# Nineteen of twenty-two gate and up pairs of a feed-forward layer on half-size weight blocks, fourteen of them by seven block products

### What is the reference?

```python
def conv_ffn(h, prev, w_gate, w_up, conv_w, conv_b, w_down):
    g = h @ w_gate
    u = h @ w_up
    l = g.shape[1]
    gp = jnp.concatenate([prev.astype(g.dtype), g], axis=1)
    gc = conv_b
    for i in range(CONV_W):
        gc = gc + conv_w[i] * gp[:, i:i + l]
    y = (jax.nn.gelu(gc) * u) @ w_down
    return y, gp[:, -(CONV_W - 1):]
...
hp = hp + mp @ w_out[l]
fp, cvp = conv_ffn(rms_norm(hp, norm_ffn[l]), zero_conv, w_gate[l], w_up[l], conv_w[l], conv_b[l], w_down[l])
hp = hp + fp
```

### What was edited?

Tiles 0 to 2 of each layer stay as they were (now unrolled). For the other 19 the frames are normalised once in fp32 (`XN`), and treated as a 2 by 2 matrix of blocks (`b11` to `b22`: upper or lower four feature tiles by first or second half of the frames). The weights of a pair are a 2 by 2 matrix as well: `a11`, `a12` the two halves of up and `a21`, `a22` the two halves of gate, each 128 x 512. Five tiles (3, 4, 10, 16 and 21) are done with eight block products. Fourteen are done with seven, by the scheme of Winograd and Strassen: four sums of weight blocks (`s1` to `s4`), four sums of frame blocks (`t1` to `t4`, made once a layer), and sums of the products behind them. Every block product is four feature tiles by three split terms, 12 matmuls of 320 columns, so a pair is 96 matmuls or 84. Split weight blocks lie in a ring of five slots. The raw pair is double buffered (`RAW`, `RAW2`). The gate and up loops of ScalarE, VectorE and TensorE are unrolled in the program.

```diff
-UNITS_PER_FFN_HALF = 2 * FF_HALF + 2 * KT
-UNITS = FFN_UNIT + FFN_HALVES * UNITS_PER_FFN_HALF
+PLAIN = 3
+DOWN_UNIT = FFN_UNIT + 2 * PLAIN
+UNITS = DOWN_UNIT + 2 * KT * FFN_HALVES
 SLOT_USES = UNITS // 2
+QUARTER = KT // 2 * P
+DIRECT = (3, 4, 10, 16, 21)
+DIRECT_BLOCKS = ("a21", "a22", "a11", "a12")
+PRODUCTS = ("a11", "s2", "s1", "s3", "a12", "a22", "s4")
+MOVING = {"a11": "b11", "s2": "t2", "s1": "t1", "s3": "t3", "a12": "b21", "a22": "t4", "s4": "b22"}
+BLOCK_SUMS = ("s1", "s2", "s3", "s4")
+FRAME_STEPS = tuple(range(KT)) + ("t1", "t3", "t2", "t4")
+FRAME_PARTS = ("b11", "b12", "b21", "b22", "t1", "t3", "t2", "t4")
+RING = 5
+RING_START = (1, 4)
+
+
+def blocks_of(t):
+    return DIRECT_BLOCKS if t in DIRECT else PRODUCTS
+
+
+RUNS = [(range(PLAIN, FF_HALF)), range(FF_HALF, FF_TILES)]
+RUN_BLOCKS = [[(t, b) for t in run for b in blocks_of(t)] for run in RUNS]
+LAYER_BLOCKS = [k for run in RUN_BLOCKS for k in run]
+FOLDED_TILES = [t for t in range(PLAIN, FF_TILES) if t not in DIRECT]
...
+        def block_slot(t, name):
+
+            q = ring_slot(t, name)
+            if q == RING - 1:
+                return EXH[:, :], EXL[:, :]
+            cols = slice(QUARTER * (q % 2), QUARTER * (q % 2 + 1))
+            return WH[:, q // 2, cols], WL[:, q // 2, cols]
+
...
+                def block_round(t, name):
+
+                    if name[0] == "a":
+                        act.wait_ge(quarters_loaded[t % 2], quarters_count(l, t))
+                    else:
+                        act.wait_ge(sum_done, sum_count(l, t, name))
+                    g, q, h = run_index(t, name), ring_slot(t, name), t // FF_HALF
+                    if g >= RING:
+                        act.wait_ge(block_used, block_count(l, t, name) - RING)
+                    elif q < RING - 1:
+                        n = (DOWN_UNIT, KT - 1) if h else (FFN_UNIT, PLAIN - 1)
+                        product_wait(act, l, n[0] + q // 2, n[1])
+                    elif h:
+                        act.wait_ge(block_used, slot_left(l, 0, (q,)))
+                    nc.scalar.activation(block_slot(t, name)[0], block_source(t, name), ACT.Copy).then_inc(block_hi, 1)
...
+                def take_first(t):
+
+                    act.wait_ge(block_used, block_count(l, t, "a11"))
+                    act.wait_ge(folded, 4 * folded_before(l, t))
+                    act.wait_ge(up_copied, CREDIT + l * FF_TILES + PLAIN)
+                    nc.scalar.activation(RS[:, 0:HALF], block_bank("a11"), ACT.Copy).then_inc(first_taken, 1)
...
+                    for t in range(FF_HALF if h else PLAIN + 1, FF_HALF * (h + 1)):
+                        last, inner = t == FF_HALF * (h + 1) - 1, t != FF_HALF
+                        direct = t in DIRECT
+                        ahead = (None,) * 4 if last else blocks_of(t + 1)[0:4]
+                        if not direct:
+                            block_round(t, "a12")
+                            block_round(t, "a22")
+                            take_first(t)
+                        if inner:
+                            gelu(t - 1)
+                        if not direct:
+                            block_round(t, "s4")
+                        if not last:
+                            block_round(t + 1, ahead[0])
+                        if inner:
+                            y_round(t - 1)
+                        if not last:
+                            block_round(t + 1, ahead[1])
+                        if direct:
+                            take_gate_rows(t)
+                            tap(t)
+                        if last:
+                            gelu(t)
+                            down_round(0, h, 0)
+                        else:
+                            block_round(t + 1, ahead[2])
+                            block_round(t + 1, ahead[3])
+                        if direct:
+                            take_up_rows(t)
+                        else:
+                            tap(t)
+                        if last:
+                            down_round(1, h, 0)
+                            y_round(t)
...
+                def block_sum(t, name):
+
+                    a = {"s1": ("a21", "a22", ALU.add), "s2": ("s1", "a11", ALU.subtract),
+                         "s3": ("a11", "a21", ALU.subtract), "s4": ("a12", "s2", ALU.subtract)}[name]
+                    dve.wait_ge(quarters_loaded[t % 2], quarters_count(l, t))
...
+                    nc.vector.tensor_tensor(block_source(t, name), block_source(t, a[0]), block_source(t, a[1]), a[2])\
+                        .then_inc(sum_done, 1)
+
+                def block_rest(t, name):
+
+                    dve.wait_ge(block_hi, block_count(l, t, name))
+                    high, low = block_slot(t, name)
+                    nc.vector.tensor_tensor(low, block_source(t, name), high.bitcast(F32), ALU.subtract)\
+                        .then_inc(block_lo, 1)
+
+                def scale_frames(k):
+
+                    nc.vector.scalar_tensor_tensor(out=XN[:, k, :], in0=X[:, k, :],
+                                                   scalar=GAIN[:, bass.ds(l, 1), 1, k], in1=RS[:, :],
+                                                   op0=ALU.mult, op1=ALU.mult).then_inc(frame_step, 1)
+
+                def frame_sum(name):
+
+                    a, b = {"t1": ("b12", "b11"), "t3": ("b22", "b12"), "t2": ("b22", "t1"), "t4": ("b21", "t2")}[name]
+                    dve.wait_ge(frame_step, frame_count(l, {"t2": "t1", "t4": "t2"}.get(name, KT - 1), FRAME_STEPS))
+                    nc.vector.tensor_tensor(frame_source(name), frame_source(a), frame_source(b), ALU.subtract)\
+                        .then_inc(frame_step, 1)
...
+                def take_second(t):
+
+                    dve.wait_ge(block_used, block_count(l, t, "s2"))
+                    dve.wait_ge(first_taken, folded_before(l, t) + 1)
+                    dve.wait_ge(up_copied, CREDIT + l * FF_TILES + t)
+                    nc.vector.tensor_tensor(RS[:, HALF:], block_bank("s2"), RS[:, 0:HALF], ALU.add).then_inc(folded, 1)
+
+                def take_third(t):
+
+                    i = folded_before(l, t)
+                    dve.wait_ge(block_used, block_count(l, t, "s3"))
+                    dve.wait_ge(gate_copied, CREDIT + 2 * (l * FF_TILES + t))
+                    dve.wait_ge(folded, 4 * i + 1)
+                    nc.vector.tensor_tensor(U3[:, :], block_bank("s3"), RS[:, HALF:], ALU.add).then_inc(folded, 1)
+
+                def take_gate_second(t):
+
+                    gate_free(t)
+                    dve.wait_ge(folded, 4 * folded_before(l, t) + 2)
+                    for out, a, b in zip(gate_rows(1), gate_parts(1, block_bank("s1")), gate_parts(1, U3[:, :])):
+                        last = nc.vector.tensor_tensor(out, a, b, ALU.add)
+                    last.then_inc(gate_copied, 1)
+                    nc.vector.tensor_tensor(RS[:, HALF:], block_bank("s1"), RS[:, HALF:], ALU.add).then_inc(folded, 1)
+
+                def take_up_first(t):
+
+                    dve.wait_ge(block_used, block_count(l, t, "a12"))
+                    dve.wait_ge(product_done, CREDIT + 2 * (l * FF_TILES + t))
+                    nc.vector.tensor_tensor(UT[:, 0:HALF], block_bank("a12"), RS[:, 0:HALF], ALU.add).then_inc(folded, 1)
+
+                def take_gate_first(t):
+
+                    dve.wait_ge(block_used, block_count(l, t, "a22"))
+                    for out, a, b in zip(gate_rows(0), gate_parts(0, block_bank("a22")), gate_parts(0, U3[:, :])):
+                        last = nc.vector.tensor_tensor(out, a, b, ALU.add)
+                    last.then_inc(gate_copied, 1)
+
+                def take_up_second(t):
+
+                    dve.wait_ge(block_used, block_count(l, t, "s4"))
+                    dve.wait_ge(folded, 4 * folded_before(l, t) + 3)
+                    nc.vector.tensor_tensor(UT[:, HALF:], block_bank("s4"), RS[:, HALF:], ALU.add)\
+                        .then_inc(up_copied, 1)
+
...
+                rstd_ready.wait(dve, l, "ffn")
+                dve.wait_ge(pads_zeroed, l + 1)
+                lo(l, FFN_UNIT + 2, 0)
+                take_gate(0)
+                scale_frames(0)
+                scale_frames(1)
+                convolve(0)
+                lo(l, FFN_UNIT + 3, 0)
+                take_up(0)
+                for k in range(2, 6):
+                    scale_frames(k)
+                frame_rest("b11")
+                lo(l, FFN_UNIT + 2, 1)
+                take_gate(1)
+                scale_frames(6)
+                scale_frames(7)
+                y_rest(0)
+                convolve(1)
+                frame_rest("b12")
+                lo(l, FFN_UNIT + 3, 1)
+                take_up(1)
+                frame_rest("b21")
+                y_rest(1)
+                take_gate(2)
+                frame_rest("b22")
+                block_rest(PLAIN, "a21")
+                convolve(2)
+                frame_sum("t1")
+                take_up(2)
```

(248 more changed lines are left out.)

192 lines of the change are left out of this document (132 added, 60 removed).

### What does the profiler show before the change?

How to read it: one execution, slowest core, us unless ns; L and a number is a source line. 1 busy time by engine, 2 the same in 40 slices (tenths; PEclk the granted TensorE clock), 3 DMA queues, 4 the chain that set the end, 5 groups by cost and what they waited for, 6 DMA issues and landing times.

```text
span 1593.2 us, 27513 instructions
## 1 busy us (share of the span) xinstructions
PE 1569.8 (99%) x10810; PEld 1495.8 (94%) x10810; DVE 780.4 (49%) x1022; ACT 564.3 (35%) x888; POOL 390.2 (24%) x437
## 2 busy tenths in 40 slices
PE   9999999999999999999999999999999999999997
PEld 6899879999999999999988997799999999999997
DVE  3324786664453245553422258857554522555522
ACT  4332266245552123332222323643455411333312
POOL 3370020432221012212306402115222200221223
PEclk9999999999999999999999999999999999999998
DMA  5321253223322222222233213612233322232222
GB/s 200 125 75 54 93 186 140 85 93 105 121 94 99 81 104 100 99 67 78 74 108 114 86 47 139 232 56 71 99 125 105 101 87 89 97 127 79 65 73 93
DMA packets 44414, 161.99 MB, mean 102 GB/s; under 512 B 5792, under 2 KB 8256, under 8 KB 43264
## 3 DMA queue, kind: packets, MB, share of 16 engines
q1 hardware_dynamic: 39680, 129.70, 25.0%
q0 software_dynamic: 2464, 28.26, 4.4%
q10 hardware_dynamic: 2208, 3.15, 0.5%
HBM read 149.08 MB, written 30.88 MB: 113 GB/s over the span
## 4 chain that ended last, share of the span: by engine, by line
PE 89%; DVE 5%; ACT 2%; issue 2%; POOL 1%; DMA 0%; POOLq 0%; DVEq 0%; ACTq 0%; SPq 0%
PE PSUM L1490 62%; PE PSUM L1540 13%; PE PSUM L1565 6%; PE PSUM L1466 4%; DVE RS L987 1%; PE PSUM L1780 1%; PE PSUM L1718 1%; PE PSUM L1556 0%; PE PSUM L1713 0%; ACT WH L728 0%; DMA CAK<-ca_kt 0%; ACT PS L799 0%; DVE XNL L1357 0%; POOL YT L691 0%; DVE CT L1395 0%
## 5 line engine op out<-in xcount | busy, mean ns | idle before, releaser
L982 DVE TENSOR_TENSOR WL<-RAW,WH 128x1024 fp32r<-128x1024 f32 (+1 forms) x216 | 294.5, 1364 | 488.6 <-ACT WH L728 488.2
L728 ACT ACTIVATE WH<-RAW 128x1024 fp32r<-128x1024 f32 (+1 forms) x216 | 211.6, 981 | 554.3 <-PE PSUM L1490 386.1
L1490 PE MATMUL PSUM<-XFH,WH 128*128 128x320 f32 x1056 | 240.8, 310 | 1.8 <-DVE WL L982 1.2
L1490 PE MATMUL PSUM<-XFH,WL 128*128 128x320 f32 x1056 | 240.0, 309 | 0.0
L1490 PE MATMUL PSUM<-XFL,WH 128*128 128x320 f32 x1056 | 239.9, 309 | 0.0
L1490 PE MATMUL PSUM<-XNH,WH 128*128 128x320 f32 x864 | 198.1, 310 | 1.0 <-DVE XNL L1357 1.0
L1490 PE MATMUL PSUM<-XNL,WH 128*128 128x320 f32 x864 | 196.7, 308 | 0.0
L1490 PE MATMUL PSUM<-XNH,WL 128*128 128x320 f32 x864 | 196.6, 308 | 0.0
L1490 PEld LDWEIGHTS PSUM<-XFH,WH 128*128 128x128 f32 x1056 | 176.3, 188 | 3.0 <-issue 2.7
L1490 PEld LDWEIGHTS PSUM<-XFH,WL 128*128 128x128 f32 x1056 | 176.3, 188 | 0.0
L1490 PEld LDWEIGHTS PSUM<-XFL,WH 128*128 128x128 f32 x1056 | 176.2, 188 | 0.0
(11 more groups left out here) (230 smaller groups left out, 2336.5 us busy)
## 6 DMA issues: line engine op xcount, KB each, us to landing
RAW<-w_gu SPq DMA_DIRECT2D x88, 512.0 KB, 3.5
RAW<-w_in SPq DMA_DIRECT2D x40, 512.0 KB, 3.6
RAW<-w_down SPq DMA_DIRECT2D x32, 384.0 KB, 3.0
RAW<-w_down SPq DMA_DIRECT2D x32, 320.0 KB, 2.8
CAK<-ca_kt SPq DMA_DIRECT2D x16, 512.0 KB, 5.0
CAV<-ca_v SPq DMA_DIRECT2D x16, 512.0 KB, 5.4
RAW<-w_out SPq DMA_DIRECT2D x16, 512.0 KB, 3.6
ca_kt_copy<-ca_kt POOLq DMA_DIRECT2D x16, 512.0 KB, 4.8
```

What stands on the lines that cost most here:

```text
L728: nc.scalar.activation(WH[:, s, 0:width], RAW[:, s, 0:width], ACT.Copy).then_inc(hi_ready[s], 1)
L982: nc.vector.tensor_tensor(WL[:, s, 0:width], RAW[:, s, 0:width], WH[:, s, 0:width].bitcast(F32), ALU.subtract).then_inc(lo_ready[s], 1)
L1490: last = nc.tensor.matmul(PSUM[:, b + a, 0:HALF], w[:, s, P * k:P * (k + 1)], x[:, HALF * a:HALF * (a + 1)], start=start and k == 0 and w ...
```

### How fast was the old version?

| | before |
|---|---|
| time, median of 3 runs | 1595.81 us (1595.32 to 1596.19) |
| the profiled execution: its own time | 1594.78 us |
| the profiled execution: span | 1593.2 us |
| granted clock of TensorE | 0.997 |
| TensorE busy | 1569.8 us (99%), 10810 matmuls |
| VectorE busy | 780.4 us (49%), 1022 instructions |
| ScalarE busy | 564.3 us (35%), 888 instructions |
| GpSimd busy | 390.2 us (24%), 437 instructions |
| chain of work that ended last | TensorE 89%, VectorE 5%, ScalarE 2%, issue 2% |
| DMA | 161.99 MB, mean 102 GB/s |

### What was predicted before the run?

TensorE was taken to bound the gate and up pairs: 28 folded pairs at 1.75 us each remove 48.9 us, and 11 us of TensorE stalls come back, so 1596 - 49 + 11 = 1558 us, range 1546 to 1582.

### Did it help?

Faster: a run takes 1.0% less time than it did.

The changed kernel takes 1578.74 us (median of 4 runs, 1578.49 to 1579.09) against 1595.64 us of the kernel before in the same comparison: a ratio of 0.9895, 95% interval 0.9882 to 0.9908. It is faster by 17 us, where 38 us were predicted.

What follows compares the result with a forecast made beforehand.

Steps and rivals of the forecast that it cites:

- That TensorE bounds the pairs and that a folded pair saves 1.75 us of it: In gate and up pairs TensorE is always busy; 84 instead of 96 matmuls take 12.22 instead of 13.97 us.
- VectorE's load of a folded pair, 11.9 to 13.9 us: In a folded pair VectorE's 23 instructions sum to 13.9 us, about 11.9 us with overlap, against TensorE's 12.2 us.
- the way to the slower side: VectorE, slowed by GpSimd and fixed-order waits, needs over 14.5 us a folded pair; about 1612 us, chance of slower 0.09.
- The 0.09 us by which one instruction overlaps the next: On VectorE, back to back, an instruction starts some 0.09 us before the listed end of the one ahead.
- A lead that direct pairs and down projections refill and a row of five folded pairs uses up: Direct pairs and down projections refill four to five blocks, at most some 7 us; five folded pairs in a row use it up.
- 11 us of TensorE stalls in both layers: TensorE waits 11 us in both layers together, most at the ends of folded runs and at tiles 4 to 6.
- Frame blocks fill VectorE's idle half at tiles 0 to 4, with stalls at tiles 4 to 6: Frame blocks add some 25 us a layer of VectorE work beside tiles 0 to 4; TensorE stalls partly at tiles 4 to 6.
- The strongest way to the slower side, over 14.5 us of VectorE a folded pair and then 1612 us: GpSimd and fixed-order waits slow VectorE, so a folded pair takes longer than before; about 1612 us, chance of slower 0.09.

### Why was the prediction right in direction and wrong in size?

The measured time, 1578.7 us against 1595.6 us before, lies inside the range (1546 to 1582 us) and on the forecast side, but the gain is 17 us where 38 us were forecast. The main cause is that VectorE, not TensorE, sets the pace within a row of folded pairs once its lead is used up: it needs 14.85 us for one, TensorE 12.3 us. The changed kernel's trace shows the 14.85 us twice in succession, and two runs show that it decides the time. With four of its 28 folded pairs put back to direct ones, so that at most three stand in a row, the kernel does 48 matmuls more and is 16 us faster (1563.0 us). With GpSimd's multiply cut to 64 of 640 columns, VectorE's period falls to 13.82 us and the time to 1552.3 us. So 26 of the 38.7 us that the folded pairs lost (against the same blocks without folding) hang on VectorE's instructions that run beside that multiply.

**That TensorE bounds the pairs and that a folded pair saves 1.75 us of it: right.** The trace after has 336 matmuls fewer, at the old pace where nothing waits (138 in 20 us). From start to start they are 0.1467 us apart, so a folded pair saves 1.76 us.

**VectorE's load of a folded pair, 11.9 to 13.9 us: this step failed.** The measured period is 14.85 us. The 23 instructions were counted rightly, and their durations alone were as the rows before gave them (0.69, 0.48, 0.90 and 0.82 us). Three things were missed:
- The weight sum that starts just behind GpSimd's multiply takes 1.78 instead of 0.69 us. That is 1.03 us of the period: with the multiply cut short the sum took 0.74 us and the period fell by as much. The instructions with two inputs were taken at their undisturbed price, and slowing by GpSimd stood only in the way to the slower side, though the trace before already had the low part of a weight unit at 1.53 to 2.60 us in 65 of 69 cases beside a two-input GpSimd instruction and at 1.21 to 1.23 us without.
- The waits in VectorE's fixed order: 0.6 us for ScalarE at the convolution and 0.3 us for a high part in each pair. They are read from the trace; no run took them out.
- The 0.09 us by which one instruction overlaps the next was taken for all 23. An instruction that has to wait for the one ahead has none of it: the two of the convolution start 0.94 us apart at 0.90 us each, and three more of a pair start 0.11 to 0.14 us behind the end of the one ahead.

Without the collision the period is 13.82 us, so the upper end of the estimate, not its middle, was the likely case even for an undisturbed VectorE.

**A lead that direct pairs and down projections refill and a row of five folded pairs uses up: right as a mechanism, mis-sized.** In the first two rows TensorE's first wait comes 32 us behind the row's first folded product (397.46 to 429.71 and 557.78 to 589.87 us), which is 2.6 pairs. VectorE takes 14.85 us for each folded pair but the last of a row (11.8 us), so over the first four of a row of five it falls 4 x 2.5 = 10 us behind TensorE, where the lead was put at 7 us at most. A direct pair between rows gives back only 1.9 us (12.2 us of VectorE beside 14.1 us of TensorE). The six rows of both layers lost 39.5 / 6 = 6.6 us each on average.

**11 us of TensorE stalls in both layers: this is the term of the sum that was mis-sized.** Measured against the kernel with the same blocks and no folding (1589.3 us), 38.7 of the 49.3 us are lost. In the trace the matmuls of the block products take 39.5 us more than their number times 0.1467 us. About 32 us of that are stalls; the list of TensorE's waits shows 25 us of them, as it counts from the modelled end of the matmul ahead. The other 7.2 us are a second price of a stall that the sum lacked: the granted clock fell to 1.2 GHz for twelve matmuls five times. Of these at most 4.3 us reach the end, as the rest only replaces waiting.

**Frame blocks fill VectorE's idle half at tiles 0 to 4, with stalls at tiles 4 to 6: the first part right, the second not seen.** From 340 to 400 us, the first folded pair beginning at 397 us, TensorE waits once for a low part, 0.27 us, with VectorE busy for over 17 of each 20 us, and its next wait is in the third folded pair, tile 7. With all pairs direct the kernel takes 1589.3 us, 7 us less than the kernel before. So the blocks, the ring and the frame sums together gave time rather than cost any; this gain was not in the sum and hid part of the miss.

**The strongest way to the slower side, over 14.5 us of VectorE a folded pair and then 1612 us: its condition came true and its time didn't.** The period was 14.85 us, longer than the 14.1 us of a plain pair, and the kernel was still faster. The mistake was to put that period on every folded pair. TensorE feels it only behind the first two or three pairs of a row, as the lead hides it until then, and the last pair of a row has a period of 11.8 us.

The Trainium skill, "TensorE: Matmul & The Clock Gate", section "Part 1: The HAM clock gate", states that the clock has two levels, 1.2 and 2.4 GHz; the traces agree, with starts 0.267 and 0.147 us apart for 320 columns and nothing held between.

### What carries over to other kernels?

When work is taken from the busiest engine and paid for on another one, compare the two by the period of one repeated unit, with waits in the fixed order and collisions in it, and not by the busy share. Where the second engine's period is the longer one, spread the cheaper units among the others: fewer folded pairs in short rows were 16 us faster here than more of them in rows of five. A VectorE instruction with two inputs in SBUF that starts behind a long GpSimd instruction has to be priced with the rest of that instruction; the trace of the kernel before often shows the dearer price already.

### What did the runs show of the hardware that was not expected?

- One VectorE instruction of 512 columns with both inputs in SBUF went from 0.69 to 1.78 us when it started 0.10 us behind a GpSimd multiply of 1.33 us, and to 0.74 us when that multiply was cut to 32 columns. An instruction with one input in PSUM kept its 0.48 us (0.477 to 0.485 us over 28 of them, 26 of which ran beside a multiply). A low part with two inputs in SBUF that started 0.51 us ahead of the multiply kept its 0.69 us (444.33 us).
- The granted clock fell five times behind a wait of 1.77 or 1.78 us that had two to four other waits ahead of it in its row. It is no rule: 0.41, 0.28 and 1.78 us were followed by a fall in layer 0, 0.41, 0.28 and 1.77 us by none in layer 1, and 0.29, 1.77, 0.27 and 1.78 us by none at the end of layer 0. In the kernel with at most three folded pairs in a row, waits of 1.77 and 1.78 us in the gate and up pairs were followed by no slow matmul.
- Inside a stretch whose pace VectorE sets, the lower clock cost nothing: the period was 14.85 us with twelve slow matmuls in it and without them.
